# The engine that adds up the squares of the layer norms: VectorE in place of GpSimd

**Profile.** One profiled execution on the slowest core, in us unless ns is written; L12 is line 12 of the kernel. 1 busy time (PEld: TensorE's weight loads), 2 busy tenths in 40 slices (PEclk: granted clock), 3 DMA queues, 4 the chain that ended last, 5 costly groups with the idle time before them and its releaser, 6 DMA issues.

```text
span 2495.6 us, 49928 instructions; the slowest of 8 cores (2486.7 to 2495.6 us)
## 1 busy us (share of the span) xinstructions
PE 2386.1 (96%) x15872; PEld 1537.3 (62%) x15872; DVE 1827.9 (73%) x3723; ACT 1313.3 (53%) x2417; POOL 350.0 (14%) x526
## 2 busy tenths in 40 slices
PE   2999998999999999999999999999999999999997
PEld 0556665666666666666665666656666566666665
DVE  4688768986778877887678855787666885588757
ACT  4434545895433564797443333478633333458844
POOL 0110003001201001210311000210021100131011
PEclk9999999999999999999999999999999999999999
DMA  9647864583427773476393745246415274534411
GB/s 258 119 75 156 184 137 74 122 203 61 77 52 136 174 165 77 86 140 116 89 189 78 132 68 94 53 72 97 69 18 102 40 131 68 106 61 80 78 27 69
DMA packets 79439, 257.67 MB, mean 103 GB/s; under 512 B 9040, under 2 KB 21328, under 8 KB 79184
## 3 DMA queue, kind: packets, MB, share of 16 engines
q0 software_dynamic: 46944, 170.41, 40.9%
q1 hardware_dynamic: 32240, 84.07, 10.5%
HBM read 416.39 MB, written 8.46 MB: 170 GB/s over the span
## 4 chain that ended last, share of the span: by engine, by line
PE 68%; DVE 13%; issue 9%; ACT 5%; DMA 2%; SPq 1%; POOL 1%; DVEq 1%; ACTq 0%; POOLq 0%
PE PS L481 68%; DVE segs L926 4%; ACT segs L707 3%; DVE xT L923 2%; DVE big L926 1%; DVE xT L926 1%; SPq L1423 1%; DMA xT<-xs 1%; DMA wsl<-wstream 1%; DVE stat L1032 1%; ACT L707 1%; DVE rows L923 1%; ACT rows L707 1%; DVEq L274 1%; DVE lns L923 1%
## 5 line engine op out<-in xcount | busy, mean ns | idle before, releaser
L481 PE MATMUL PS<-hT,wsl 128*128 128x362 bf16 (+9 forms) x9312 | 1471.0, 312 | 65.0 <-ACT hT L707 48.9
L481 PEld LDWEIGHTS PS<-hT,wsl 128*128 128x128 bf16 x9312 | 904.3, 98 | 542.6 <-issue 82.4
L481 PE MATMUL PS<-big,wsl 128*128 128x298 bf16 (+6 forms) x3264 | 520.9, 311 | 0.0
L481 PEld LDWEIGHTS PS<-big,wsl 128*128 128x128 bf16 x3264 | 319.3, 98 | 164.2 <-issue 0.8
L1365 POOL DMA_DIRECT2D wsl<-wstream x278 | 152.0, 549 | 1316.1 <-PE PS L481 1228.2
L926 DVE SCALAR_TENSOR_TENSOR segs<-segs,vecs_s 128x362 f32<-128x362 f32 (+5 forms) x528 | 305.4, 578 | 36.7 <-ACT segs L707 3.4
L707 ACT ACTIVATE segs<-PS,vecs_s 128x364 f32<-128x364 f32 (+14 forms) x456 | 247.5, 543 | 140.4 <-PE PS L481 117.9
L926 DVE SCALAR_TENSOR_TENSOR big<-PS,vecs_s,segs 128x362 bf16<-128x362 f32 (+13 forms) x444 | 253.9, 578 | 88.8 <-PE PS L481 70.0
L707 ACT ACTIVATE segs<-segs,vecs_s 128x298 f32<-128x298 f32 (+5 forms) x528 | 295.8, 579 | 41.2 <-DVE segs L926 18.4
L707 ACT ACTIVATE segs<-PS,hb 128x362 f32<-128x362 f32 (+6 forms) x288 | 156.4, 550 | 290.7 <-PE PS L481 259.1
L926 DVE SCALAR_TENSOR_TENSOR segs<-segs,PS 128x362 f32<-128x362 f32 (+6 forms) x288 | 148.0, 516 | 152.8 <-PE PS L481 106.8
(11 more groups left out here) (95 smaller groups left out, 1674.7 us busy)
## 6 DMA issues: line engine op xcount, KB each, us to landing
wsl<-wstream POOLq DMA_DIRECT2D x278, 512.0 KB, 8.0
rows<-wada SPq DMA_DIRECT2D x83, 512.0 KB, 6.0
rows<-wstream POOLq DMA_DIRECT2D x46, 512.0 KB, 7.3
big<-wada SPq DMA_DIRECT2D x13, 512.0 KB, 21.3
rows<-xs SPq DMA_DIRECT2D x8, 576.0 KB, 4.3
rows<-wpool SPq DMA_DIRECT2D x8, 512.0 KB, 14.5
xT<-xs SPq DMA_DIRECT2D x2, 1448.0 KB, 32.1
rows<-bv SPq DMA_DIRECT2D x4, 512.0 KB, 7.6
```

Source lines behind the costliest of these rows:

```text
L481: return p.e.matmul(out, lhsT, rhs, start=start, stop=stop)
```

**Old kernel.**

| | before |
|---|---|
| median of 3 executions | 2501.26 us (2497.89 to 2855.31) |
| profiled execution, its own time | 2497.14 us |
| span of its slowest core | 2495.6 us |
| TensorE matmul busy | 2386.1 us (96%) |
| VectorE busy | 1827.9 us (73%) |
| ScalarE busy | 1313.3 us (53%) |
| GpSimd busy | 350.0 us (14%) |
| chain that ended last | PE 68%, DVE 13%, issue 9%, ACT 5% |

**Task.**

```python
for l in range(DEPTH):
    h = x * (1.0 + sc1) + sh1
    z = h @ w_in[l] + b_in[l]
    ...                                   # three mixers, their gates
    merged = g_a * y_a + g_b * y_b + g_c * y_c
    x = layer_norm(ALPHA * x + gt1 * (merged @ w_o[l]), ln1_g[l], ln1_b[l])
    h = x * (1.0 + sc2) + sh2
    up_a, up_g = jnp.split(h @ w_up[l] + b_up[l], 2, axis=-1)
    f = jax.nn.gelu(causal_dwconv(up_a, conv_ffn[l]) + conv_ffn_b[l]) * up_g
    x = layer_norm(ALPHA * x + gt2 * (f @ w_down[l]), ln2_g[l], ln2_b[l])
```

**Patch.** The tuple that names the norms whose squares are added up on VectorE goes from the last one to all 24.

```diff
 HIST = 108
 PE_START = 48.0
-SQ_ON_VECTOR = (23,)
+SQ_ON_VECTOR = tuple(range(24))
 ONES_MIX = 4
```

**After the run.** New time over old: 1.0026, so close to no change.

The changed kernel takes 2506.07 us (median of 18 executions, against 2504.66 us for the kernel before in the same rounds); its ratio to the kernel before is 1.0026, 95% interval 1.0018 to 1.0034. So it is slower by 0.26%, about 6.5 us, which is within 2%. The direction was forecast, the size (+22 us) was not. (Executions with one die at a lower clock are left out of the ratio, and so the medians differ less than it says.) The profiled execution spans 2503.0 us on its slowest core; the medians of the two dies are 2497.5 and 2498.6 us, 6.1 and 6.5 us more than before.

A forecast was written before the change was run, and what follows sets the result against it. TensorE was taken to bound the kernel (busy 96%), with VectorE close where the change acts. 12 x 2 = 24 us, less freed weight loads, plus a little for the clock, gave +22 us: 2523 us, 8 in 10 between 2497 and 2550.

The forecast's parts named there:

- about 2 us per norm: Token-mixing norms: about 3 us of additions, about 1 us taken back, GpSimd's wait replaced by VectorE's; 12 x 2 = 24 us.
- The channel-mixing norms cost nothing: Twelve norms in the down projection: no cost, since a channel comes only every 22 matmuls and VectorE idles between.
- Five or six new additions stand ahead of the last channel sum, about 3 us: VectorE's in-order queue in each token-mixing norm: the new square additions ahead of the last channel sum cost about 3 us.
- About 1 us per norm is taken back because GpSimd no longer stretches VectorE's sums: Token-mixing norms: some VectorE additions, stretched from 0.52 to 1.01 us beside GpSimd, shorten again, about 1 us per norm.
- GpSimd's wait is replaced by a VectorE wait of like size: TensorE's wait for GpSimd's square sum, 7.0 us in all over twelve norms, becomes a VectorE wait of like size.
- Weight loads freed from GpSimd's queue, and a lower clock after longer stalls: Loads no longer queued behind GpSimd's additions save a few microseconds; matmuls at the lower clock after longer stalls cost a little.
- The way to the other side, VectorE's idle time absorbs the additions, for about 2491 us: Token-mixing stretches: VectorE's idle tenth absorbs the additions, stretched ones shorten, GpSimd's 7.0 us and load waits vanish; about 2491 us.

**Why the prediction was right in direction and wrong in size.**

The main cause of the measured outcome: in the twelve token-mixing norms VectorE, which runs its queue in order, is held longer by the square sums. Its last channel sum of a norm ends 0.63 us later (9.71 to 10.34 us after the first residual, mean of twelve), and the first instruction behind the norm, with which the work for TensorE's later matmuls begins, starts 0.55 us later (10.37 to 10.92 us, mean over four cores). The prediction had put the delay at about 2 us per norm. Twelve norms at 0.55 us are 6.6 us, and the program became about 6.5 us longer (ratio 1.0026, 1.0018 to 1.0034). That this queue sets the time was tested: with six of the square additions made twice the output projections, the stage in which these norms lie, took 33.5 us longer still, and with all square sums left out of these norms 11.4 us less than in the changed kernel.

- *The channel-mixing norms cost nothing*: right. The down projections take 317.2 us in both kernels, and with those twelve norms alone moved to VectorE the output projections took 347.7 us, as before the change.
- *Five or six new additions stand ahead of the last channel sum, about 3 us*: this step failed. With the square sums left out altogether the last channel sum came after 8.84 us, in the changed kernel after 10.34 us: six additions cost 1.50 us. Two things were overlooked. An addition of 0.53 us, started behind one that it does not depend on, costs the queue 0.44 us. And in the kernel before VectorE stood still for 0.17 us ahead of six of the seven channel sums, because each needs the residual written just ahead of it; with squares in between, four of the six gaps go, and each gives back 0.26 us. Together that is 6 x 0.44 - 4 x 0.26 = 1.6 us. That it was these gaps, and no general idle time, shows in a second set: with six of the additions made twice, the second six filled none of the gaps that are left and added 2.59 us per norm to the queue (6 x 0.43). They made the output projections 33.5 us longer, 23.3 us of it with TensorE standing still and 10.2 us in matmuls at a lower clock; the first set had cost 11.4 us.
- *About 1 us per norm is taken back because GpSimd no longer stretches VectorE's sums*: right in size, 0.87 us (9.71 us in the kernel before against 8.84 us with no square sums on either engine). But it was 58% of what the additions cost the queue, not a third, and so the net came out at 0.63 us.
- *GpSimd's wait is replaced by a VectorE wait of like size*: wrong. The last sum of squares ended 1.03 us after the last channel sum on GpSimd and ends 0.44 us after it on VectorE, at the same moment as before (10.74 and 10.78 us after the first residual). TensorE's waits at the matmuls with ones, which take both sums over the channels, fell from 11.9 to 7.5 us on core 0 and from 13.3 to 10.5 us on core 2.
- *Where the loss shows* was not foreseen. It is not at the matmuls with ones but behind them: VectorE used to be done with the norm at 9.71 us and to stand still for a moment for ScalarE (0.48 us in the norm looked at), and is now held until 10.78 us. TensorE's wait for the merged branches went from 12.9 to 18.4 us on core 0, that for the first products of the channel mixer from 5.7 to 7.7 us. The first of these rows cannot be read as a delay of that size: with no square sums it is 18.0 us as well, since a TensorE that no longer stops at the matmuls with ones comes to the merged branches earlier. All of that core's waits together grew by 4.6 us, as did its span.
- *Weight loads freed from GpSimd's queue, and a lower clock after longer stalls*: neither shows. Waits for weights went from 10.3 to 9.8 us on that core, its granted clock from 0.994 to 0.995. The second effect is there when the stalls are longer: with the additions made twice TensorE stood still for 50.0 us in the output projections, at a granted clock of 0.959 there, against 26.7 us and 0.989 in the changed kernel.
- *The way to the other side, VectorE's idle time absorbs the additions, for about 2491 us*: the stretched sums did shorten and GpSimd's wait did go, but the second set shows that idle time as such absorbs nothing; only the gaps behind the residuals did.

The traces show that a VectorE addition with two inputs in SBUF is stretched by GpSimd's additions, up to 1.29 us for 0.53 us in the norm looked at, with GpSimd adding a constant beside the changed kernel. The residual, which has one input in PSUM (where TensorE's results lie) and one in SBUF, keeps its median of 0.58 us with GpSimd's additions beside. The Trainium skill has this in "SBUF — State Buffer", section "Who interferes with whom": VectorE and GpSimd share a read port, and a VectorE instruction with two SBUF inputs contends with a GpSimd instruction that reads SBUF, one with a single SBUF input, outside the modes that use two ports, does not. The trace agrees with that.

What stays open: the 53.6 us that idle GpSimd additions cost beside VectorE's in the output projections (38.2 us of it with TensorE standing still, 15.4 us in matmuls at a granted clock of 0.931) were not taken apart into the length of GpSimd's instruction and the moment it starts. For the kernel without square sums there is no ratio of whole times; the 11.4 us are a stage's difference of one profile on four cores, at a lower clock (0.981 against 0.989), and that kernel also frees ScalarE's two buffers of squares at once, which was not tested by itself. And no run changed the order of VectorE's queue alone: the price of a gap is read from the timelines.

**What to carry to other kernels.**

Price work that is added to an in-order queue by the spacing of starts at that place, not by the duration of one instruction, and look first for dependent neighbours: an independent instruction put between them costs its spacing less the gap that it fills (0.44 less 0.26 us here). That works once; the next one costs its full spacing. And when two engines that stretch each other swap work, count how often their instructions meet: seven GpSimd additions in a norm made the last channel sum 0.87 us later beside seven VectorE sums, and 3.94 us later beside fourteen, though the two GpSimd additions are not quite alike (medians 0.96 and 1.03 us).

**What the runs showed of the hardware that was not expected.**

- A VectorE addition of 128x362 in float32 lasts 0.53 us; independent ones start 0.44 us apart. Behind a residual of 0.59 us an addition that needs its result starts after 0.76 us, one that does not after 0.50 us.
- GpSimd's additions beside a VectorE that adds back to back stretched single additions from 0.53 to 1.29 us and the output projections with their twelve norms by 53.6 us in all, eight times what the change itself cost, although nothing waited for them. Of this, 15.4 us were matmuls that took longer at a granted clock of 0.931 against 0.989.
